# V turned to tokens in the features stage, and the scan's chunk loads at four places of a step (RWKV-7 block, one core)

## Chip, core and metric

The kernel runs on one core of one Trainium2 chip. The metric is the device time of one execution in microseconds, the median of the runs. Engines are named as in the profile: PE is TensorE (PEld its weight loads), DVE is VectorE, ACT is ScalarE, POOL is GpSimd, SP is SyncE, which only issues transfers here. ACTq and SPq are the DMA issues on ACT's and SP's instruction streams.

## What is computed

A model of two blocks in float32 over 512 main and 256 context tokens with 1024 channels: attention, an MLP, then the RWKV-7 mixer, more MLPs and attention variants. The change touches only the mixer's features and its scan. The scan, per head (16 heads of 64 channels), in both directions, the context tokens ahead of the main ones:

```python
def step(s, inp):
    r_t, w_t, k_t, v_t, a_t, b_t = inp
    sa = jnp.einsum('bhvk,bhk->bhv', s, a_t)
    s = s * w_t[:, :, None, :] + sa[..., None] * b_t[:, :, None, :] + v_t[..., None] * k_t[:, :, None, :]
    return s, jnp.einsum('bhvk,bhk->bhv', s, r_t)
...
s_fwd, yc_fwd = wkv_scan(rc, decc[0], kc, vc, nac, bc, zero, False)
s_bwd, yc_bwd = wkv_scan(rc, decc[1], kc, vc, nac, bc, zero, True)
_, y_fwd = wkv_scan(r, dec[0], k, v, na, b, s_fwd, False)
_, y_bwd = wkv_scan(r, dec[1], k, v, na, b, s_bwd, True)
```

## The kernel before

Every engine has a program written out by hand; each runs in order, and semaphores (`sig`, `wait_ge`) tie them. The stages follow one another: `feat_*` (features) computes r, decays, k, kk, b and v, `scan_*` runs the recurrence, `read_*` the readout.

**Features.** The last of its six products is V (`MIXES[5]`): 16 tiles, tile `t` being 128 channels (`m`) of the main segment (512 tokens, `s` = 0) or of the context (256 tokens, `s` = 1). PE computes a tile with 24 matmuls (L1271 to L1273), ACT copies it to SBUF (L1486), SP stores it, channels on partitions, as slot 6 of the scratch tensor `s_fe` (L1712), which holds decays, r, k, kk and b in the slots 0 to 5. The scan starts when all stores have landed (`scan_start`).

**Scan.** The 768 tokens are 12 chunks of 64: step `i` handles one chunk in direction 0 and one in direction 1, the first four steps the context chunks, where no output is wanted. Within a chunk the recurrence is solved in blocks: triangular products `g` of keys and queries (L1884), inverses of their 16 x 16 blocks (POOL, ahead of time), merges `q4`, `x4`, `q5`, `x5` to the 64 x 64 inverse (L1913, L1924, L1931, L1941), then `z` (L1953 for the part with V, L1964 for the part with the state `SS`), `u` (L1977), the new state `s` (L2000) and, in main steps, the output, `ys` (L1987) and `y` (L2009). `bt` (L1892) turns keys to tokens.

While step `i` is solved, chunk `i + 3` is prepared: DVE and ACT make its gates (L2162, L2163, L2045, L2046), DVE its products with them (`tilde`, L2180 to L2190, in two parts, "keys" and "queries"; the "queries" part waits for `ys` of step `i`), ACT the copy `b2` (L2052). PE's order within a step is that of `scan_order`: g(0), z, q4, g(1), x4, q5, bt, x5, v(0), ys, u, v(1), s, y, where (0) and (1) are the directions. PSUM banks are handed out in turn (`TURNS`, six banks).

**V in the scan.** `z`, `s` and `y` need V with tokens on partitions, in the half of the right-hand side `UV` (the profile calls it x, as it lies in the tensor X) that `u` doesn't fill. So each chunk of V is loaded into `VV` (L2065), PE transposes it with 8 transposes for each direction (`v`, L1901), and ACT copies it into `UV` with 4 copies for each (L2099, L2101). ACT also evacuates `z` (L2071), `u` (L2075, with DVE L2194 for the other half), `bt` (L2092) and `y` (L2087).

**Loads.** Chunk `i + 4`'s decays (L2059, 256 KB a direction) and its r, k, kk, b (L2060, 1 MB a direction, 768 KB for a context chunk) and V of chunk `i + 3` (L2065, 256 KB a direction) are issued by ACT in one place, at the end of a step. The tile name is late, the source s_fe.

**Inverses.** SP stores the blocks of chunk `i + 2` (`blocks_out`, L2333), brings them to POOL's layout (L2369), stores POOL's inverses (L2343, L2345) and loads them for PE (`loaded_t` L2353, `loaded_a` L2362, tile xa). All of SP's transfers are in order on its own queue, the profile's q1; ACT's are on q10.

Of the kernel before, what the change touches and what calls it, by code (L numbers as in the profile page):

```python
# [8 lines left out]
P = 128  # L9
# [8 lines left out]
TT = T + TC  # L18
# [139 lines left out]
def program(nc, ins, out_d, scratch):  # L158
# [1030 lines left out]
    FE, BON, YS = scratch["fe"], scratch["bon"], scratch["ys"]  # L1189
# [14 lines left out]
    NB = alloc(stF, [P, 24], name="nb")  # L1204
    stF.close()
# [11 lines left out]
    r_out, bon_out = sig("r_stored"), sig("bonus_stored")  # L1217
    unit_done["feat"] = ft_mm
# [33 lines left out]
    def feat_pe(e):  # L1252
# [104 lines left out]
        for t in range(16):  # L1357
            tile(5, *KV[t])
# [153 lines left out]
    def tm_free_v(e, t):  # L1512
        i = t % 12
        if t > 11:
            e.wait_ge(*tm_out[i].at("v", t - 12))
            if KV[t - 12][1] == 0:
                e.wait_ge(*ft_dv.at("bon", KV[t - 12][0]))
            return
# [10 lines left out]
    def feat_dve(e):  # L1529
# [118 lines left out]
        mix(5)  # L1648
        for t in range(16):
# [3 lines left out]
            else:  # L1653
                e.wait_ge(*ft_ac.at("evac", 5, m, s))
                e.wait_ge(*ft_ac.at("bonus", m))
                e.tensor_tensor(BS[:, m, :], BS[:, m, :], TM[t % 12][:, :], MUL).then_inc(*ft_dv.up("bon", m))

# [8 lines left out]
    def feat_sp(e):  # L1666
# [40 lines left out]
        for t in range(16):  # L1707
# [31 lines left out]
    VV = [[late(7200 + 1024 * d + 512 * j, 8, CH) for j in range(2)] for d in range(2)]  # L1739
# [48 lines left out]
    def late_free(e):  # L1788
        for d in range(2):
            e.wait_ge(*sn_dv[d].at("tilde", NCH - 1))  # L1790
            e.wait_ge(*sn_mm[d].at("v", NCH - 1, 1))

    def scan_order():

        for i in range(-2, NCH):
            now, new, next_ = i >= 0, i + 2 < NCH, 0 <= i + 1 < NCH
# [15 lines left out]
            if next_:  # L1812
                yield "v", (0,), i + 1, 2
# [4 lines left out]
            if next_:  # L1818
                yield "v", (1,), i + 1, 2
# [16 lines left out]
    def sbank_free(e, *tile):  # L1836
# [4 lines left out]
        elif SPLACE[tile] >= 6:  # L1841
            seg, d, i, k = TURNS[SPLACE[tile] - 6]
            if seg in ("bt", "v", "z", "u"):
                e.wait_ge(*sn_ac[d].at(seg, i, k))
            if seg not in ("bt", "v", "z"):
# [7 lines left out]
    def scan_start(e):  # L1853

        after(e, ft_mm, ft_ac, ft_dv, ft_po, r_out, bon_out, *tm_out)
# [14 lines left out]
    def scan_pe(e):  # L1870
# [25 lines left out]

        def v(d, i):
            e.wait_ge(*sn_v[d][i % 2].at(i))
            for hf in range(2):
                for j in range(4):  # L1900
                    x = e.transpose(sbank("v", d, i, hf)[0:64, j * P:j * P + P], VV[d][i % 2][:, 4 * hf + j, :], ID)  # L1901
                x.then_inc(*sn_mm[d].up("v", i, hf))
# [42 lines left out]
        def z(i):  # L1945
            for d in range(2):
                e.wait_ge(*sn_ac[d].at("v", i, 1))
# [65 lines left out]
        single = {"g": g, "bt": bt, "v": v, "s": s, "y": y}  # L2013
# [18 lines left out]
    def scan_act(e):  # L2032
# [20 lines left out]

        def load(d, i):

# [2006 lines left out]
```

## Time and profile before

| | |
|---|---|
| median of 3 runs | 3956.15 us (3955.01 to 3963.13) |
| the profiled execution | 3956.97 us, its span 3955.1 us |
| busy share of the span | PE 89%, DVE 53%, ACT 39%, POOL 6% |
| chain that ended last | PE 76%, DVE 10%, ACT 7%, issue 4%, DMA 2% |
| V tiles of the features stage | 1433 to 1501 us |
| scan | 1504 to 1934 us |

The span runs from the first to the last instruction. "Chain" is the work that ended last, followed back; "issue" in it is time for which the profile shows nothing that the engine waited for. The granted clock (PEclk) is 1.00 at 2.4 GHz and 0.50 at 1.2 GHz. A scan step has no mark of its own in the profile; here a period is counted from one `x5` (L1941) to the next.

### The profile page before, as it was taken

Reading aid. Unit: us, or ns where it says so; the run is one execution under the profiler, and the core shown is the slowest. Engines: PE = TensorE matmul, PEld = TensorE weight load, DVE = VectorE, ACT = ScalarE, POOL = GpSimd, SP = SyncE. Lnnn points to the kernel's source line nnn. Section 1 sums busy time; section 2 is a strip of 40 time slices with the busy share of each in tenths; the row PEclk is TensorE's granted clock in tenths of the full one; section 3 lists DMA queues with packets and bytes.
Section 4 is the critical chain, followed back from the end, with each engine's and each line's share of the span. In section 5 each row is a group of like instructions: output and inputs, shape, how many; then the busy total and the mean of one; then the engine's idle time right before and its main releaser. Section 6 shows DMA issues by size and latency. Waiting matters only on the chain.

```text
span 3955.1 us, 59928 instructions
## 1 busy us (share of the span) xinstructions
PE 3516.3 (89%) x24692; PEld 2766.8 (70%) x24692; DVE 2079.8 (53%) x3396; ACT 1534.9 (39%) x2762; POOL 241.9 (6%) x447
## 2 busy tenths in 40 slices
PE   6877899999967885778889999978999999799999
PEld 4644478888855665767568887756888666568886
DVE  4365453334476654766444545764444645544445
ACT  4466542222244642333433332534333434443334
POOL 0011000000000102334300000000000000000000
PEclk9989999999989986899899999978999999899999
DMA  4011113332114546766322223101222121022221
GB/s 193 32 65 64 60 61 137 118 139 86 54 67 123 158 115 170 175 168 151 121 85 96 96 96 106 54 35 59 95 98 96 70 78 54 32 80 96 86 101 59
DMA packets 294205, 378.48 MB, mean 96 GB/s; under 512 B 240432, under 2 KB 243376, under 8 KB 259248
## 3 DMA queue, kind: packets, MB, share of 16 engines
q1 hardware_dynamic: 280560, 328.78, 25.7%
q10 hardware_dynamic: 13376, 45.88, 3.2%
q8 instruction: 198, 3.24, 0.3%
q14 instruction: 71, 0.58, 0.0%
HBM read 330.56 MB, written 44.06 MB: 95 GB/s over the span
## 4 chain that ended last, share of the span: by engine, by line
PE 76%; DVE 10%; ACT 7%; issue 4%; DMA 2%; POOL 0%; SPq 0%; ACTq 0%; DVEq 0%; POOLq 0%
PE ps L257 18%; PE ps L258 18%; PE ps L259 18%; PE ps L776 2%; PE ps L1271 1%; PE ps L1272 1%; PE ps L1273 1%; DVE mx L1571 1%; ACT s L807 1%; PE ps L1913 1%; PE ps L339 1%; DVE wlo L249 1%; PE ps L766 1%; ACT whi L242 1%; PE ps L1884 1%
## 5 line engine op out<-in xcount | busy, mean ns | idle before, releaser
L242 ACT ACTIVATE whi<-panel 128x512 fp32r<-128x512 f32 (+1 forms) x519 | 437.3, 843 | 577.4 <-PE ps L259 574.8
L249 DVE TENSOR_TENSOR wlo<-panel,whi 128x512 fp32r<-128x512 f32 (+1 forms) x519 | 498.3, 961 | 290.5 <-ACT whi L242 281.1
L257 PE MATMUL ps<-dh,whi 128*128 128x512 f32 (+1 forms) x1280 | 474.2, 370 | 0.0
L258 PE MATMUL ps<-dh,wlo 128*128 128x512 f32 (+1 forms) x1280 | 471.3, 368 | 0.0
L259 PE MATMUL ps<-dl,whi 128*128 128x512 f32 (+1 forms) x1280 | 471.0, 368 | 0.0
L257 PE MATMUL ps<-xh,whi 128*128 128x512 f32 x1088 | 442.8, 407 | 25.1 <-DVE xl L2642 19.1
L258 PE MATMUL ps<-xh,wlo 128*128 128x512 f32 x1088 | 429.0, 394 | 0.0
L259 PE MATMUL ps<-xl,whi 128*128 128x512 f32 x1088 | 428.5, 394 | 0.0
L257 PE MATMUL ps<-hh,whi 128*128 128x512 f32 (+1 forms) x960 | 351.7, 366 | 26.3 <-DVE hl L460 26.2
L259 PE MATMUL ps<-hl,whi 128*128 128x512 f32 (+1 forms) x960 | 339.6, 354 | 0.0
L258 PE MATMUL ps<-hh,wlo 128*128 128x512 f32 (+1 forms) x960 | 339.3, 353 | 0.0
L1112 DVE TENSOR_TENSOR relu<-relu 128x512 f32<-128x512 f32 (+1 forms) x160 | 102.1, 638 | 367.5 <-ACT relu L1087 367.5
L257 PEld LDWEIGHTS ps<-dh,whi 128*128 128x128 f32 x1280 | 241.3, 189 | 46.7 <-issue 3.3
L259 PEld LDWEIGHTS ps<-dl,whi 128*128 128x128 f32 x1280 | 241.1, 188 | 40.7
L258 PEld LDWEIGHTS ps<-dh,wlo 128*128 128x128 f32 x1280 | 241.4, 189 | 40.2
L257 PEld LDWEIGHTS ps<-xh,whi 128*128 128x128 f32 x1088 | 207.4, 191 | 88.3 <-issue 23.0
L1087 ACT ACTIVATE relu<-ps 128x512 f32<-128x512 f32 (+1 forms) x160 | 88.7, 554 | 427.6 <-PE ps L259 427.6
L258 PEld LDWEIGHTS ps<-xh,wlo 128*128 128x128 f32 x1088 | 208.0, 191 | 45.8 <-issue 5.1
L259 PEld LDWEIGHTS ps<-xl,whi 128*128 128x128 f32 x1088 | 207.5, 191 | 44.5
L257 PEld LDWEIGHTS ps<-hh,whi 128*128 128x128 f32 x960 | 183.0, 191 | 67.9 <-issue 28.0
L258 PEld LDWEIGHTS ps<-hh,wlo 128*128 128x128 f32 x960 | 183.7, 191 | 27.3 <-issue 4.3
L259 PEld LDWEIGHTS ps<-hl,whi 128*128 128x128 f32 x960 | 183.2, 191 | 25.1
(539 smaller groups left out, 5966.7 us busy)
## 6 DMA issues: line engine op xcount, KB each, us to landing
panel<-in_w SPq DMA_DIRECT2D x248, 1024.0 KB, 4.8
late<-s_fe ACTq DMA_DIRECT2D x16, 1024.0 KB, 7.3
late<-s_fe ACTq DMA_DIRECT2D x48, 256.0 KB, 6.8
s_fe<-x SPq DMA_DIRECT2D x37, 256.0 KB, 2.7
late<-s_fe ACTq DMA_DIRECT2D x8, 768.0 KB, 6.8
s_fe<-x SPq DMA_DIRECT2D x40, 128.0 KB, 2.1
s_ia<-panel SPq DMA_DIRECT2D x24, 128.0 KB, 4.9
s_ia<-gg SPq DMA_DIRECT2D x24, 128.0 KB, 3.0
```

Of the source, the lines that this page charges most:

```text
L242: e.activation(unit(u)[0][:, 0:kc, :], w, ACT.Copy).then_inc(*w_hi.up(u))
L249: e.tensor_tensor(lo[:, 0:kc, :], w, hi[:, 0:kc, :].bitcast(F32), SUB).then_inc(*w_lo.up(u))
L257: e.matmul(out, hi[:, k, :], xh, start=k == 0, stop=False)
L258: e.matmul(out, lo[:, k, :], xh, start=False, stop=False)
L259: last = e.matmul(out, hi[:, k, :], xl, start=False, stop=k == kc - 1)
L339: i = e.matmul(ada_bank(n)[32 * j:32 * j + 32, 0:256], SCW[:, 2 * k:2 * k + 32], w[:, k * 256:k * 256 + 256], start=k < 4, stop=k > 3)
L766: x = e.transpose(B[4 + t % 2][:, i * P:i * P + P], S4[n % 3][:, i, j * P:j * P + P], ID)
L776: x = e.matmul(B[6][rows, :], VT[:, blocks[j - 2], 64 * g:64 * g + 64], PT[j - 2][:, :], start=j == 2, stop=j == nb + 1)
L807: e.activation(s[:, i, 0:nb * P], s[:, i, 0:nb * P], ACT.Exp, bias=sm[:, i, 1:2], accum_out=sm[:, i, 2:3]).then_inc(*at_ac.up("exp", n, i))
L1087: e.activation(r, B[t % 6][:, 0:n], ACT.Relu).then_inc(*self.ac.up("relu", f))
L1112: e.tensor_tensor(r, r, r, MUL).then_inc(*self.dv.up("sq", f))
L1271: e.matmul(out, hi[:, k, :], xh, start=k == 0, stop=False)
```

## The change

In the features stage PE turns each V tile with `turned`, one tile late, 4 transposes of 128 x 128 for a main tile and 2 for a context tile (48 in all), DVE copies the result to one of three buffers `VS`, and SP stores it with two DMAs (one for each half of the channels) into a new scratch tensor `s_vt` with tokens in rows. In the scan, V's transposes and ACT's copies are gone. ACT loads each direction's V with two DMAs of 128 KB straight into `UV`. The loads of a step now stand at four places of ACT's program: r, k, kk, b of direction 0 behind the `z` copies, those of direction 1 behind both directions' gates, V ahead of the `u` copies, the decays at the end. The first two are for chunk `i + 3`, where they were for `i + 4`.

```diff
-    FE, BON, YS = scratch["fe"], scratch["bon"], scratch["ys"]
+    FE, VTM, BON, YS = scratch["fe"], scratch["vt"], scratch["bon"], scratch["ys"]
...
@@ feat_pe
-        for t in range(16):
-            tile(5, *KV[t])
+        def turned(t):
+            m, s = KV[t]
+            e.wait_ge(*ft_ac.at("evac", 5, m, s))
+            if t > 1:
+                e.wait_ge(*ft_dv.at("vs", t - 2))
+            for j in range(BOTH[s][1] // P):
+                x = e.transpose(B[4 + t % 2][:, j * P:j * P + P], TM[t % 12][:, j * P:j * P + P], ID)
+            x.then_inc(*ft_mm.up("turned", t))
+
+        for t in range(17):
+            if t < 16:
+                tile(5, *KV[t])
+            if t > 0:
+                turned(t - 1)
@@ feat_dve, behind the bonus of tile t
+            e.tensor_copy(VS[t % 3][:, 0:nb, :], B[4 + t % 2][:, 0:nb * P].rearrange("p (b n) -> p b n", n=P)).then_inc(
+                *ft_dv.up("vs", t))
@@ feat_sp
-            e.wait_ge(*ft_ac.at("evac", 5, m, s))
-            e.dma_start(fe_dst(6, m, BOTH[s]), TM[t % 12][:, 0:n].rearrange(
-                "p (c t) -> p c t", t=CH)).then_inc(*tm_out[t % 12].up("v", t, by=16))
+            o = BOTH[s][0]
+            e.wait_ge(*ft_dv.at("vs", t))
+            for par in range(2):
+                e.dma_start(VTM[par, o:o + n, m * CH:m * CH + CH].rearrange("(b p) n -> p b n", p=P),
+                            VS[t % 3][:, 0:n // P, par * CH:par * CH + CH]).then_inc(
+                                *vs_out[t % 3].up(*((t,) if par else (t, "even")), by=16))
@@ scan_order
-            if next_:
-                yield "v", (0,), i + 1, 2
...
-            if next_:
-                yield "v", (1,), i + 1, 2
@@ scan_pe, z
-                e.wait_ge(*sn_ac[d].at("v", i, 1))
+                e.wait_ge(*sn_v[d][i % 2].at(i))
@@ scan_act
+        def load_decays(d, i):
+            if i > 0:
+                e.wait_ge(*sn_dv[d].at("tilde", i - 1))
+            e.dma_start(LD[d][:, 4 * d, :, :], FE[CHUNKS[d][i], :, 5 * d, :, :]).then_inc(*sn_d[d].up(i, by=16))
+
         def load(d, i):
-
             c, first = CHUNKS[d][i], 1 if CHUNKS[d][i] < 8 else 2
             if i > 0:
                 e.wait_ge(*sn_dv[d].at("tilde", i - 1))
-            e.dma_start(LD[d][:, 4 * d, :, :], FE[c, :, 5 * d, :, :]).then_inc(*sn_d[d].up(i, by=16))
             e.dma_start(LD[d][:, first - d:5 - d, :, :], FE[c, :, first:5, :, :]).then_inc(*sn_ld[d].up(i, by=16))

         def load_v(d, i):
             if i > 1:
-                e.wait_ge(*sn_mm[d].at("v", i - 2, 1))
-            e.dma_start(VV[d][i % 2][:, :, :], FE[CHUNKS[d][i], :, 6, :, :]).then_inc(*sn_v[d][i % 2].up(i, by=16))
+                chunk_done(e, d, i - 2)
+            for par in range(2):
+                c = CHUNKS[d][i]
+                e.dma_start(UV[d][i % 2][half(1 - par), par:16:2, :], VTM[par, c * CH:c * CH + CH, :].rearrange(
+                    "t (h n) -> t h n", n=CH)).then_inc(*sn_v[d][i % 2].up(*((i,) if par else (i, "even")), by=16))
...
-        load(0, 0)
-        load(1, 0)
+        load_decays(0, 0)
+        load_decays(1, 0)
         for i in range(-3, NCH):
...
             if next_:
+                load(0, i + 3)
                 gates(0, i + 3)
                 gates(1, i + 3)
+                load(1, i + 3)
...
             if 0 <= i + 1 < NCH:
-                if i > 0:
-                    chunk_done(e, 0, i - 1)
-                    chunk_done(e, 1, i - 1)
-                v(0, i + 1)
+                load_v(0, i + 1)
+                load_v(1, i + 1)
             for d in range(2):
                 if i >= 0:
                     u(d, i)
-            if 0 <= i + 1 < NCH:
-                v(1, i + 1)
             if next_:
                 b2(1, i + 3)
             if i + 4 < NCH:
-                load(0, i + 4)
-                load(1, i + 4)
-            if 0 <= i + 3 < NCH:
-                load_v(0, i + 3)
-                load_v(1, i + 3)
+                load_decays(0, i + 4)
+                load_decays(1, i + 4)
```

On PE, in a main step, from `x5` to the first rows of `s`, before:

```order
L1941 MATMUL ps<-xt,qq 64x64 [waits scan_dve1]
L1941 MATMUL ps<-xt,qq 64x64 x15
L1901 MATMUL ps<-cst,late 64x128 [waits scan_v0_0,scan_act0]
L1901 MATMUL ps<-cst,late 64x128 x7
L1987 MATMUL ps<-ar,ss 64x64 [waits scan_act1,scan_act0]
L1987 MATMUL ps<-ar,ss 64x64 x31
L1977 MATMUL ps<-zz,xt 64x64 [waits scan_dve0,scan_act1,scan_act0,scan_dve1]
L1977 MATMUL ps<-zz,xt 64x64 x31
L1901 MATMUL ps<-cst,late 64x128 [waits scan_v1_0,scan_dve1,scan_dve0]
L1901 MATMUL ps<-cst,late 64x128 x7
L2000 MATMUL ps<-x,bt 64x64 [waits scan_dve0,scan_act0]
L2000 MATMUL ps<-x,bt 64x64 x15
```

The same place now (L1959 is `x5`, L2005 `ys`, L1995 `u`, L2018 `s`):

```order
L1959 MATMUL ps<-xt,qq 64x64 [waits scan_dve1]
L1959 MATMUL ps<-xt,qq 64x64 x15
L2005 MATMUL ps<-ar,ss 64x64 [waits scan_act1,scan_act0]
L2005 MATMUL ps<-ar,ss 64x64 x31
L1995 MATMUL ps<-zz,xt 64x64 [waits scan_dve0,scan_act1,scan_act0,scan_dve1]
L1995 MATMUL ps<-zz,xt 64x64 x31
L2018 MATMUL ps<-x,bt 64x64 [waits scan_dve0,scan_act0,scan_act1]
L2018 MATMUL ps<-x,bt 64x64 x15
```

Both groups of 8 transposes are gone; `ys` follows `x5`, and `s` follows `u`.

On ACT, in a main step, from the `u` copies to the end of the loads, before (L2075 `u`, L2099 and L2101 V, L2052 `b2`, the DMAs as named above):

```order
L2075 ACTIVATE x<-ps 64x8x64 [waits scan_mm1]
L2099 ACTIVATE x<-ps 64x4x64 [waits scan_mm1]
L2101 ACTIVATE x<-ps 64x4x64
L2099 ACTIVATE x<-ps 64x4x64 [waits scan_mm1]
L2101 ACTIVATE x<-ps 64x4x64
L2052 ACTIVATE late<-late 128x8x64 [waits scan_mm1,scan_dve1]
L2059 DMA late<-s_fe 128x512 [waits scan_dve0]
L2060 DMA late<-s_fe 128x2048
L2059 DMA late<-s_fe 128x512 [waits scan_dve1]
L2060 DMA late<-s_fe 128x2048
L2065 DMA late<-s_fe 128x512 [waits scan_mm0]
L2065 DMA late<-s_fe 128x512 [waits scan_mm1]
```

Now, from `b2` of direction 0 to the decay loads (L2070 `b2`, L2088 the V loads, L2099 `u`, L2075 the decay loads):

```order
L2070 ACTIVATE late<-late 128x8x64 [waits scan_mm0,scan_dve0]
L2088 DMA x<-s_vt 64x8x64 [waits scan_mm0]
L2088 DMA x<-s_vt 64x8x64
L2088 DMA x<-s_vt 64x8x64 [waits scan_mm1]
L2088 DMA x<-s_vt 64x8x64
L2099 ACTIVATE x<-ps 64x8x64 [waits scan_mm0]
L2099 ACTIVATE x<-ps 64x8x64 [waits scan_mm1]
L2070 ACTIVATE late<-late 128x8x64 [waits scan_mm1,scan_dve1]
L2075 DMA late<-s_fe 128x512 [waits scan_dve0]
L2075 DMA late<-s_fe 128x512 [waits scan_dve1]
```

And the other two places, at the beginning of the next step (L2095 `z`, L2063 and L2064 the gates, L2081 r, k, kk, b):

```order
L2095 ACTIVATE zz<-ps 128x512 [waits scan_mm0]
L2095 ACTIVATE zz<-ps 128x512 [waits scan_mm1]
L2081 DMA late<-s_fe 128x2048 [waits scan_dve0]
L2063 ACTIVATE late<-late 128x520 [waits scan_dve0]
L2064 ACTIVATE late<-late 128x520
L2063 ACTIVATE late<-late 128x520 [waits scan_dve1]
L2064 ACTIVATE late<-late 128x520
L2081 DMA late<-s_fe 128x2048 [waits scan_dve1]
```

Six issues in a row have become two behind the `b2` of direction 1, two around the gates, and four ahead of the `u` copies.

## Rows read from the trace of the kernel before

**Rows 1.** Windows by period; us, busy time and count of each engine, PEclk, DMA share, GB/s
```profile
1579.89:1613.84 33.95, 25.29 (x688) 23.46 (x689) 19.06 (x41) 10.48 (x23) 10.46 (x31) 0.75 0.73 173
...
1643.07:1671.31 28.24, 22.60 (x690) 20.60 (x692) 23.81 (x44) 10.82 (x23) 12.27 (x31) 0.94 0.73 188
1671.31:1700.75 29.44, 21.73 (x688) 20.00 (x689) 21.71 (x42) 10.35 (x22) 12.00 (x31) 0.94 0.68 173
1700.75:1734.81 34.06, 27.12 (x818) 25.00 (x820) 23.35 (x44) 11.91 (x25) 11.98 (x31) 0.90 0.70 173
1734.81:1768.19 33.38, 25.26 (x816) 23.52 (x817) 22.73 (x42) 11.44 (x24) 12.74 (x31) 0.90 0.67 170
1768.19:1802.89 34.70, 27.17 (x816) 24.91 (x817) 23.43 (x43) 11.57 (x25) 12.53 (x31) 0.85 0.64 161
1802.89:1836.30 33.41, 25.17 (x817) 23.47 (x817) 23.87 (x43) 11.54 (x25) 12.68 (x31) 0.90 0.69 177
1836.30:1863.65 27.35, 23.52 (x818) 21.75 (x820) 22.33 (x38) 9.85 (x21) 12.41 (x31) 1.00 0.53 109
```

**Rows 2.** Chain that ended last: start us, us, what
```profile
1736.82 0.99 PE ps L1901 x8
...
1751.40 4.37 issue
...
1819.43 4.96 issue
```

**Rows 3.** Windows of 4 us around that stall
```profile
1748.00:1752.00 4.00, 3.19 (x142) 2.83 (x139) 3.90 (x9) 1.65 (x3) 3.22 (x11) 1.00 1.06 397
1752.00:1756.00 4.00, 0.23 (x4) 0.22 (x4) 0.74 (x2) 0.03 (x1) 2.03 (x6) 0.69 0.97 313
1756.00:1760.00 4.00, 4.00 (x86) 3.88 (x85) 1.96 (x4) 1.65 (x3) 0.00 (x0) 0.50 0.90 115
```

**Rows 4.** Timeline of ACT in the same step
```profile
1735.81 0.63 ACT L2052 ACTIVATE late<-late 128x512 f32<-128x512 f32 x1
...
1741.09 1.07 ACT L2075 ACTIVATE x<-ps 64x512 f32<-64x512 f32 x2 [2.02 <-PE ps L1977]
...
1747.31 1.02 ACTq L2065 DMA_DIRECT2D late<-s_fe  x2
```

**Rows 5.** Timeline of DVE in the same step
```profile
1740.01 0.71 DVE L2185 TENSOR_TENSOR ar<-late 128x512 f32<-128x512 f32 x1 [2.45 <-PE ps L1987]
...
1742.07 1.30 DVE L2194 COPY x<-ps 64x512 f32<-64x512 f32 x2
```

**Rows 6.** DMA queues, 1520 to 1932 us: packets, MB, share of 16 engines; one issue with median us to landing
```profile
q1 hardware_dynamic: 153776, 31.99, 39.3%
q10 hardware_dynamic: 9624, 33.15, 22.9%
q8 instruction: 73, 1.20, 1.2%
...
in<-s_ia SPq DMA_DIRECT2D x12, 128.0 KB, 4.6
```

**Rows 7.** Timeline of SP's queue: issues
```profile
1721.19 4.21 SPq L2345 DMA_DIRECT2D s_it<-rt  x1
...
1736.95 2.31 SPq L2362 DMA_DIRECT2D xa<-s_it  x2
```

**Rows 8.** Chain that ended last, transfers in it
```profile
1501.44 1.95 DMA s_fe<-x
...
1529.40 10.16 DMA in<-s_ia
...
1589.53 11.87 DMA xa<-s_it
```

**Rows 9.** Windows of the V tiles in the features stage, and 128 x 128 transposes of the attention stage in the chain
```profile
1433.00:1501.40 68.40, 67.37 (x372) 58.31 (x372) 17.64 (x20) 15.23 (x25) 0.00 (x0) 0.95 0.31 90
...
249.98 0.59 PE ps L766 x4
```

More of the change, by code:

```diff
@@ L1204, in program @@
     NB = alloc(stF, [P, 24], name="nb")
+    VS = [alloc(stF, [P, 4, P], name="vs") for _ in range(3)]
     stF.close()
@@ L1217, in program @@
     r_out, bon_out = sig("r_stored"), sig("bonus_stored")
+    vs_out = [sig(f"v{i}_stored") for i in range(3)]
     unit_done["feat"] = ft_mm
@@ L1648, in feat_dve, with turned @@
         mix(5)
+        def turned(t):
+            m, s = KV[t]
+            nb = BOTH[s][1] // P
+            e.wait_ge(*ft_mm.at("turned", t))
+            if t > 2:
+                e.wait_ge(*vs_out[t % 3].at(t - 3))
+            e.tensor_copy(VS[t % 3][:, 0:nb, :], B[4 + t % 2][:, 0:nb * P].rearrange("p (b n) -> p b n", n=P)).then_inc(
+                *ft_dv.up("vs", t))
         for t in range(16):
@@ L1656, in feat_dve @@
                 e.tensor_tensor(BS[:, m, :], BS[:, m, :], TM[t % 12][:, :], MUL).then_inc(*ft_dv.up("bon", m))
+            if t > 0:
+                turned(t - 1)
+        turned(15)
     def feat_pool(e):
@@ L1738, in program @@
     EM = [late(6160 + 520 * d, 8, CH + 1) for d in range(2)]
-    VV = [[late(7200 + 1024 * d + 512 * j, 8, CH) for j in range(2)] for d in range(2)]
     BK = [late(9248 + 1536 * d, 8, 3, CH) for d in range(2)]
@@ L1790, in late_free @@
             e.wait_ge(*sn_dv[d].at("tilde", NCH - 1))
-            e.wait_ge(*sn_mm[d].at("v", NCH - 1, 1))
+            e.wait_ge(*sn_mm[d].at("bt", NCH - 1))
     def scan_order():
         for i in range(-2, NCH):
-            now, new, next_ = i >= 0, i + 2 < NCH, 0 <= i + 1 < NCH
+            now, new = i >= 0, i + 2 < NCH
             if new:
@@ L1842, in sbank_free @@
             seg, d, i, k = TURNS[SPLACE[tile] - 6]
-            if seg in ("bt", "v", "z", "u"):
+            if seg in ("bt", "z", "u"):
                 e.wait_ge(*sn_ac[d].at(seg, i, k))
-            if seg not in ("bt", "v", "z"):
+            if seg not in ("bt", "z"):
                 e.wait_ge(*sn_dv[d].at(seg, i, k))
@@ L1853, in scan_start @@
     def scan_start(e):
-        after(e, ft_mm, ft_ac, ft_dv, ft_po, r_out, bon_out, *tm_out)
+        after(e, ft_mm, ft_ac, ft_dv, ft_po, r_out, bon_out, *(x for i, x in enumerate(tm_out) if i % 4 < 3), *vs_out)
     def blocks(t):
@@ L1895, in bt @@
             x.then_inc(*sn_mm[d].up("bt", i))
[L1897 to L1902, printed above, removed]
         def q(seg, i):
@@ L2093, in bt @@
                     *sn_ac[d].up("bt", i, par))
-        def v(d, i):
-            for hf in range(2):
-                src = sbank("v", d, i, hf)[0:64, :].rearrange("p (j a c) -> p j a c", j=4, a=2)
-                e.wait_ge(*sn_mm[d].at("v", i, hf))
-                e.activation(UV[d][i % 2][0:64, 8 * hf + 1:8 * hf + 8:2, :], src[:, :, 1, :], ACT.Copy).then_inc(
-                    *sn_ac[d].up("vo", i, hf))
-                e.activation(UV[d][i % 2][64:128, 8 * hf:8 * hf + 8:2, :], src[:, :, 0, :], ACT.Copy).then_inc(
-                    *sn_ac[d].up("v", i, hf))
-        load(0, 0)
-        load(1, 0)
+        load_decays(0, 0)
+        load_decays(1, 0)
         for i in range(-3, NCH):
@@ L4046 @@
     scratch = {
-        "fe": nc.dram_tensor("s_fe", (12, P, 7, 8, CH), dt, kind="Internal").ap(),
+        "fe": nc.dram_tensor("s_fe", (12, P, 6, 8, CH), dt, kind="Internal").ap(),
+        "vt": nc.dram_tensor("s_vt", (2, TT, 8 * CH), dt, kind="Internal").ap(),
         "at": nc.dram_tensor("s_at", (8, P, TT), dt, kind="Internal").ap(),
```

4 lines of the change are left out of this document (2 added, 2 removed).

## Prediction

> **What bounds the kernel now.** The chain that ended last is mostly PE, so I looked at the two stretches that the change touches. In the features stage's V tiles PE is busy 67.37 of 68.40 us [rows 9]: whatever PE gets to do there is paid in full. The scan is another matter. Cut into periods from `x5` to `x5` [rows 1], its four full main periods take 34.06, 33.38, 34.70 and 33.41 us, 135.55 together. The period that follows them has as many matmuls (818) and takes 27.35 us. It differs in what is loaded: no chunk is left to fetch but the last V, the DMA share is 0.53 where it was 0.64 to 0.70, and the clock is 1.00 where it was 0.85 to 0.90. DVE has 38 operations in it for 42 to 44 and is busy about 1 us less, so a full period without what the others suffer would be about 28 us.
>
> What they suffer is in the chain: "issue" of 4.37 us at 1751.40 and 4.96 us at 1819.43 [rows 2]. Between 1752 and 1756 PE ran four matmuls, and the profile shows nothing that it waited for [rows 3]. ACT's chunk loads, 3 MB, go out just before, the last at 1747.31 to 1748.33 [rows 4]; the DMA engines are at shares of 1.06 and 0.97 with 397 and 313 GB/s just then, and after the stall PE has a clock of 0.50, its 1.2 GHz level, for 4 us [rows 3]. PE's instructions come by DMA too: the queue "instruction" q8 brought 1.20 MB in 73 packets in the scan [rows 6], 16 KB each. My reading is that PE runs dry because such a packet stands behind the burst of loads. That is inferred from the coincidence, not shown.
>
> **What the change costs in the features stage.** 48 transposes of 128 x 128 on a full PE. V's transposes in the scan take 0.99 us for 8 [rows 2], 0.124 us each; the attention stage's, of the new ones' shape, 0.59 us for 4, 0.148 us [rows 9]. That is 6.0 to 7.1 us; I take 6.5. ACT's copies, DVE's new copies (about 0.65 us, as 1.30 us for two of L2194 [rows 5]) and SP's stores lie beside PE, which is the only full engine there (DVE 17.64, ACT 15.23 of 68.40 us [rows 9]). The last tile adds its own tail before the scan may start: two transposes 0.3, a DVE copy 0.5, one more DMA issue with the semaphores 1.2, so about 2.0 us ahead of the landing, which is now 1.95 us [rows 8] and stays. Together **+8.5 us** (7 to 11).
>
> **What leaves the scan.** In a main step v(0), 0.99 us, stands between `x5` and `ys` [rows 2]. DVE idles 2.45 us for `ys`, then makes the queries, the `u` copies and direction 1's products before it can add to the state [rows 5]; so all of that moves up by the 0.99 us. v(1) lies beside DVE's `u` copies and gives nothing. In context steps there is no `ys`, and DVE follows `x5` anyway: nothing. Seven main steps prepare a next V: **-7 us** (-4 to -12, if v(1) and ACT's eight copies count at times). Nothing new takes v(0)'s place on PE.
>
> **What the spread gives.** (a) The four full main periods: 135.55 us against 4 x 27.35 = 109.4 is 26.2 us at the most. Two loads of 1 MB still go out right behind `z`, where SP also stores POOL's inverses, so I don't count on all of it: 60%, **-15.7 us** (0 to -26.2). (b) The first period, 33.95 us, ends its wait with a transfer of xa that took 11.87 us to land [rows 8] behind the same burst. With at most 1 MB ahead of it in place of 3 MB I give that period the 28.24 us of an undisturbed context period [rows 1], about **-6 us** (0 to -8). (c) The other context periods: 29.44 against 28.24 us [rows 1], and one more of its kind, **-2 us** (0 to -3). (d) At the scan's start POOL's first input took 10.16 us to land [rows 8], where 4.6 us is usual [rows 6]; it stood behind the burst of step -2. The loads of direction 1 now go out later there, behind the gates, and DVE's products wait for them, but the chain runs through POOL: **-4 us** (+2 to -5.6).
>
> **What the new V loads cost.** Bytes stay the same, 512 KB a step, but pieces go from 2 KB to 256 B, from 256 of them a step to 2048. At q10's rate (33.15 MB in 22.9% of 16 engines x 412 us, 22 GB/s an engine) and at q1's, which are such packets and smaller (31.99 MB in 39.3%, 12 GB/s) [rows 6], 0.5 MB takes 1.5 or 2.6 us of all 16 engines: 1.1 us more in a step whose DMA work is about 23 us (0.69 x 33.41 [rows 1]). Hidden at 28 us a period, though the share rises to about 0.85; this is one reason for the 60%. V is issued some 10 us before `z` needs it, and lands in about 5.
>
> The Trainium skill speaks against this part: its page "DMA: Bandwidth & Descriptors", section "Specifications", has 512 B as the least transfer for line rate. The two rates above agree in direction, 12 against 22 GB/s; the sum would not change by it, since the loads lie beside other work.
>
> **Sum.** 8.5 - 7 - 15.7 - 6 - 2 - 4 = -26.2 us. It is made against the profiled execution (3956.97 us, span 3955.1), which is 0.8 us above the median; on the median 3956.15 that gives **3930 us**.
>
> **Rivals.**
> *The stall isn't the burst's.* Then spreading gives nothing, (a) to (d) are 0, and 8.5 - 7 leaves 3958 us. For it: the period of 28.24 us has the same loads and hardly a stall, at a DMA share of 0.73 [rows 1]. Against it: the one main period without loads is the one without a stall. A mixed form of it is that total DMA work decides, not its shape: the same 23 us of it in a shorter period; then a quarter is won and the time is 3950 us. Chance of both 0.24.
>
> The Trainium skill has a rule that is on this rival's side: "Runtime: NRT & Kernel Launch", section "Instruction fetch mechanics", says that an engine fetches its instructions in blocks of 16 KiB over a DMA queue of its own and that this is mostly hidden. The size agrees with the 16 KB packets of q8; whether it stays hidden here is what the change tries.
>
> *Slower: ACT's V issues hold up the `u` copies.* ACT is free of `b2` at 1736.44, and four DMA issues now stand ahead of `u`. DVE's `u` copies end at 1743.37 [rows 5], 1 us sooner now, so ACT's (1.07 us [rows 4]) may start at 1741.3 at no cost: 4.9 us for four issues, 1.2 us each. SP issues such DMAs (64 partitions, 256 B pieces) at 2.31 us for two, in just this place [rows 7]; the L2065 issues take 0.51 us [rows 4]. It fits, barely. What is queued behind is ACT's `u`, then PE's `s`, DVE's state and all of the next step. Over 11 steps the gain of 26.2 us is used up when the four take 7.3 us, 1.8 us each; with the 2.1 us each that half of a slow issue of 4.21 us would be [rows 7] the delay is 3.5 us a step, 38 in all, and the time 3968 us. Chance 0.13.
>
> *All of the stalls go.* 8.5 - 7 - 26.2 - 8 - 3 - 5.6: 3915 us. For it: nothing in a step is then over 1 MB. Chance 0.13.
>
> **How the numbers follow.** The forecast, with a range of its own of 3920 to 3944 us, has 0.50. The range for 8 in 10 goes from the case without stalls to the first rival: 3912 to 3958 us. A change of 0.2%, 8 us, is about what this kernel's measurement can tell. Faster by more: 0.50 + 0.13 and a part, 0.07, of the first rival, 0.70. Within 0.2%: 0.18. Slower: 0.12.
>
> **What the profile after would show.** Right: main periods of 28 to 30 us, the granted clock 0.95 or more in them, no "issue" above 2 us behind `z`; `ys` straight after `x5`; the V tiles' stretch 6 to 7 us longer; POOL's first input within 6 us of its issue; four V issues of up to 1.2 us with ACT's `u` copy not released late. Wrong: stalls of 4 us still there, merely moved behind the two loads of 1 MB; DVE's keys waiting for those loads, which are now issued a step later than before; `z` waiting for V's transfer; or `s` released by ACT's `u` copy.

## The result and the profile after

| | before | after |
|---|---|---|
| median | 3957.26 us (3951.01 to 3972.08, 16 runs) | 3948.27 us (3938.07 to 3952.18, 16 runs) |
| ratio to before, 95% interval | | 0.997 [0.9961, 0.9979] |
| the profiled execution, its span | 3956.97, 3955.1 us | 3942.68, 3940.9 us |

The change is 0.3% faster, 12 us by the ratio, under half of the 26 us of the forecast. Timed once more later on (experiment 10) its ratio was 0.9979 [0.9966, 0.9992].

The periods from `x5` to `x5` (L1959 now) of the kernel after, as in [rows 1]; columns us, then PE, PEld, DVE, ACT and POOL busy with counts, PEclk, DMA share, GB/s:

```profile
1590.43:1617.36 26.93, 20.94 (x672) 19.97 (x673) 19.07 (x41) 7.56 (x15) 10.50 (x31) 0.87 0.89 193
...
1704.73:1740.27 35.54, 25.50 (x801) 24.03 (x801) 23.18 (x43) 8.74 (x17) 11.19 (x31) 0.86 0.85 170
1740.27:1770.97 30.70, 22.72 (x804) 21.44 (x801) 23.49 (x43) 9.21 (x17) 12.24 (x31) 0.94 0.85 174
1770.97:1800.89 29.92, 23.54 (x804) 21.88 (x801) 22.48 (x43) 8.56 (x17) 10.68 (x31) 0.94 0.89 193
1800.89:1832.46 31.57, 23.84 (x801) 22.62 (x801) 22.65 (x43) 8.64 (x17) 11.57 (x31) 0.89 0.83 183
1832.46:1859.10 26.64, 22.69 (x803) 21.50 (x801) 20.56 (x38) 6.38 (x12) 10.27 (x31) 0.94 0.66 115
```

The four full main periods are 127.7 us together, where they were 135.55 [rows 1], and no two are alike. Not shown are the other three context periods, 27.67, 31.98 and 27.72 us. ACT has 8 operations less in each, PE 16, as the change says. The DMA share has gone from 0.64 to 0.70 up to 0.83 to 0.89.

The stalls are still there. Three of the chain that ended last, start us, us, what:

```profile
1733.32 3.37 issue
...
1744.00 1.62 issue
...
1825.76 2.78 issue
```

From 1560 us to the readout the chain has 18 such stalls of 1.2 us or more, 37.3 us together; before it had 14, 39.7 us, among them those of [rows 2]. They are shorter, and more. Two stalls of the kernel before, 3.83 us at 1905.83 and 3.48 us at 1912.65, lie behind the last chunk load: SP issues 5 MB for the readout from 1900.83 on, and the DMA engines are at a share of 0.95 to 1.02. The forecast didn't price them, and the change doesn't touch their cause. One of the stalls of the kernel after came before the 35.54 us period was half over; first the chain there, then windows of 4 us around it:

```profile
1711.05 0.71 PE ps L2018 x17
1711.76 2.21 issue
1713.97 2.08 PE ps L2018 x33
```

```profile
1708.00:1712.00 4.00, 2.40 (x125) 2.15 (x114) 3.32 (x7) 1.07 (x2) 0.00 (x0) 1.00 1.30 184
1712.00:1716.00 4.00, 2.03 (x38) 2.03 (x40) 2.86 (x8) 0.63 (x1) 0.31 (x1) 0.59 1.19 135
1716.00:1720.00 4.00, 4.00 (x81) 3.93 (x77) 2.41 (x3) 0.60 (x1) 3.38 (x8) 0.55 0.79 170
```

This is [rows 3] again in another place: PE stops in the middle of `s` (L2018) without a wait, and then runs at a granted clock of 0.55 to 0.59. But the DMA engines move 135 to 184 GB/s here, where it was 397: at a share of 1.2 to 1.3 they are as full with small pieces as they were with the megabytes. What they carry is SP's transfers of POOL's inverses and the new V loads, of which ACT's timeline shows the issues (ACTq, L2088):

```profile
1705.26 0.55 ACTq L2088 DMA_DIRECT2D x<-s_vt  x1
...
1705.85 0.80 ACTq L2088 DMA_DIRECT2D x<-s_vt  x1
...
1706.69 1.32 ACTq L2088 DMA_DIRECT2D x<-s_vt  x2
1709.71 1.07 ACT L2099 ACTIVATE x<-ps 64x512 f32<-64x512 f32 x2 [3.07 <-PE ps L1995]
```

The four issues end at 1708.01, and the `u` copies (L2099) at 1709.71 had been waiting for PE's `u`, not for them.

In the features stage the chain gives the transposes of main tiles, then the tail of the last tile up to the scan's first instruction on ACT (L2052):

```profile
1455.00 0.44 PE ps L1365 x4
...
1464.02 0.44 PE ps L1365 x4
```

```profile
1510.14 0.43 DVE vs L1670
1510.66 0.51 SPq L1741
1511.21 0.54 SPq L1746
1511.79 0.45 SPq L1741
1512.28 1.87 DMA s_vt<-vs
1514.39 0.36 ACT L2052
```

A pair of tiles takes 9.02 us. The DMA queues from 1520 to 1932 us, as in [rows 6]:

```profile
q1 hardware_dynamic: 154279, 35.31, 45.8%
q10 hardware_dynamic: 32118, 35.40, 30.0%
q8 instruction: 72, 1.18, 1.2%
```

### The profile page after: what moved, and what is told of

Its sections match the earlier page's. It is cut to its first block, busy times and chain, and to the rows that moved or that the text cites. A ratio compares the mean times of both kernels' runs of the same rounds, so it can differ in the third digit from the quotient of the medians.

```text
span 3940.9 us, 59593 instructions
## 1 busy us (share of the span) xinstructions
PE 3490.1 (89%) x24548; PEld 2746.6 (70%) x24548; DVE 2084.0 (53%) x3412; ACT 1500.2 (38%) x2666; POOL 234.0 (6%) x447
## 4 chain that ended last, share of the span: by engine, by line
PE 76%; DVE 10%; ACT 7%; issue 4%; DMA 2%; POOL 0%; SPq 0%; ACTq 0%; DVEq 0%; POOLq 0%
PE ps L257 18%; PE ps L258 18%; PE ps L259 18%; PE ps L776 2%; PE ps L1273 1%; ACT s L807 1%; PE ps L1275 1%; PE ps L1274 1%; DVE mx L1585 1%; PE ps L339 1%; PE ps L766 1%; DVE wlo L249 1%; ACT whi L242 1%; DVE xml L1569 1%; PE ps L2611 1%
## 5 line engine op out<-in xcount | busy, mean ns | idle before, releaser
L257 PE MATMUL ps<-hh,whi 128*128 128x512 f32 (+1 forms) x960 | 352.5, 367 | 26.3 <-DVE hl L460 26.2
L259 PEld LDWEIGHTS ps<-hl,whi 128*128 128x128 f32 x960 | 183.7, 191 | 25.3
```

The costliest lines, as they stand in the source:

```text
L257: e.matmul(out, hi[:, k, :], xh, start=k == 0, stop=False)
L259: last = e.matmul(out, hi[:, k, :], xl, start=False, stop=k == kc - 1)
```

## The experiments

Each ratio is to the kernel before, on the same chip, with its 95% interval. "Main" is the sum of the four full main periods of the profiled execution, "load-free" the period after them, "stalls" the sum of the chain's "issue" rows of 1.2 us or more from 1560 us to the readout. The last three columns come from one execution each. The sum of the stalls doesn't rank the times: it is lower in experiments 2 and 7 than in faster kernels.

| | median us | ratio | main | load-free | stalls |
|---|---|---|---|---|---|
| before | | | 135.55 | 27.35 | 39.7 |
| after | 3948.27 | 0.997 [0.9961, 0.9979] | 127.7 | 26.64 | 37.3 |
| 1 spread, V loads early | 3956.55 | 0.9987 [0.9976, 0.9998] | 134.2 | 33.28 | 33.6 |
| 2 V part alone | 3960.68 | 1.0 [0.9991, 1.001] | 129.1 | 30.66 | 32.2 |
| 3 wide V pieces | 3944.78 | 0.9963 [0.9949, 0.9977] | 126.7 | 30.46 | 37.0 |
| 4 small r, k, kk, b loads | 3944.62 | 0.996 [0.9948, 0.9972] | 125.5 | 29.78 | 31.6 |
| 5 spread alone | 3948.52 | 0.9971 [0.9961, 0.9982] | 130.8 | 28.95 | 37.5 |
| 6 more bursts | 3972.32 | 1.0027 [1.0018, 1.0035] | 137.1 | 34.28 | 49.9 |
| 7 wide, V loads late | 3951.52 | 0.9974 [0.9961, 0.9987] | 129.0 | 26.29 | 27.1 |
| 8 small xt and xa loads too | 3934.64 | 0.9932 [0.9919, 0.9945] | 119.4 | 28.18 | 20.6 |
| 9 spread in halves | 3944.56 | 0.9959 [0.9944, 0.9974] | 127.2 | 30.51 | 36.3 |
| 10 the change again | 3949.02 | 0.9979 [0.9966, 0.9992] | 127.0 | 29.75 | 40.6 |
| 11 wide again | 3943.61 | 0.9957 [0.9943, 0.9971] | 127.5 | 26.93 | 32.7 |
| 12 wide and halves | 3952.34 | 0.9979 [0.9966, 0.9992] | 131.1 | 30.80 | 36.2 |

The theory at the outset was that of the forecast: bursts of loads keep PE's instructions waiting, so taking them apart gives the stalls back. Its rivals were that the stalls are not the bursts', and that the small pieces of the new V loads cost what the spread gains.

**1 and 5, the spread alone.** The kernel before with the loads at the change's places (for both), and V's loads in front of ACT's V and `u` copies (1) or at the end of the step, as before (5).

```diff
             if next_:
+                load(0, i + 3)
                 gates(0, i + 3)
                 gates(1, i + 3)
+                load(1, i + 3)
...
+            load_v(0, i + 3); load_v(1, i + 3)      # 1: here; 5: behind the decays
...
-                load(0, i + 4)
-                load(1, i + 4)
+                load_decays(0, i + 4)
+                load_decays(1, i + 4)
```

> The kernel before with the loads at the four places of a step alone: V keeps its slot, its load in 2 KB pieces (now where the changed kernel has its V loads), PE's 8 transposes a direction and ACT's copies; the features stage is the old one. Theory (the V part gives little and costs some 10 us in the features stage plus new stalls behind V's 256 B pieces): 15 to 28 us less than the kernel before, so 3930 to 3942 us, faster than the changed kernel; granted clock over 0.95 in main periods and no stall behind x5. Rival (the spread gives little, the changed kernel's gain comes from V's transposes having left the scan): within 5 us of the kernel before.

> The kernel before with the loads of r, k, kk and b behind the z copies and behind the gates, the decays and V at the end of the step. It differs from e1_spread in the place of the V loads alone: they no longer stand ahead of ACT's V and u copies. Theory (in e1_spread the spread's gain was eaten by ACT's order, 13.7 us of ACT's V copies and 6.0 us of its u copies having entered the chain): 8 to 14 us less than the kernel before, ACT's V copies back to about 1 us of the chain. Rival (the spread itself gives nothing while V is transposed in the scan): within 4 us of the kernel before, like e1_spread.

Experiment 5 is the whole gain of the change, 0.9971, without its V part. Experiment 1, which differs by the place of two DMA issues, keeps less than half of it, far from the 15 to 28 us expected. Its chain shows why:

```profile
1714.84 1.01 PE ps L1901 x8
...
1715.87 0.33 ACTq L2068
...
1716.32 0.38 ACT x L2102
...
1717.52 0.38 ACT x L2104
...
1717.92 0.60 ACT x L2078
...
1718.61 1.40 PE ps L2000 x30
```

The V issue of direction 1 (L2068) takes only 0.33 us, but it may not start before PE has read the buffer that it fills: `load_v` waits for the transposes v(1) (L1901), which PE does behind `u`. Direction 0's V copies (L2102, L2104) and the `u` copy (L2078) follow in ACT's order, and PE's `s` (L2000) waits for the last of them. Summed over the scan, 13.7 us of the chain are such V copies and 6.0 us `u` copies, where the kernel before has 0.7 and 2.7. So the loss comes from this experiment's own wait, not from the time that issues take, which is what the forecast feared; the change's V loads wait for a chunk finished long before (`chunk_done`).

**2, the V part alone.** The change with the decays, r, k, kk and b loaded together at the step's end again.

```diff
-                load(0, i + 3)
...
-                load(1, i + 3)
...
                 load_decays(0, i + 4)
+                load(0, i + 4)
                 load_decays(1, i + 4)
+                load(1, i + 4)
```

> The changed kernel with all loads of decays, r, k, kk and b at the end of the step again, for chunk i + 4; V is turned in the features stage and loaded straight into the right-hand sides. Theory: slower than the kernel before by 3 to 15 us (10 us in the features stage, 7 us won by v(0), new stalls behind V's small pieces, and the old stall behind z still there). Rival (V's removal is what gains): 5 to 12 us less than the kernel before.

1.000, which neither the theory nor the rival had: what the features stage pays, the scan gives back, and no more. With the 11.5 us of experiment 5 it adds up to the 12 us of the change.

**3 and 11, wide pieces.** The change with the right-hand sides ordered by the parity of the head, so that a half of V lands in rows of 2 KB. Experiments 10 and 11 ran beside each other.

```diff
+    def uvh(h):
+        return 8 * (h % 2) + h // 2
...
-                e.dma_start(UV[d][i % 2][half(1 - par), par:16:2, :], VTM[par, c * CH:c * CH + CH, :].rearrange(
+                e.dma_start(UV[d][i % 2][half(1 - par), 8 * par:8 * par + 8, :], VTM[par, c * CH:c * CH + CH, :].rearrange(
```

> The changed kernel with the right-hand sides ordered by the parity of the head, so that each V load writes 2 KB pieces (64 of them in a DMA of 128 KB, where there were 512 of 256 B); nothing else differs. Theory (the pieces' size makes the stalls of 1.6 to 2.2 us behind x5 and lifts the DMA share to 0.85): 6 to 15 us less than the changed kernel, DMA share of a main period back to about 0.73, and no stall near the u copies. Rival (the stalls come from the total of bytes, or from SP's transfers alone): within 3 us of the changed kernel.

> The changed kernel itself, beside the two others of this call on one chip. 0.997 as measured first; its profile tells how far the stalls and periods of one execution differ from those of another of the same kernel, which I expect to be up to 5 us in the scan.

> The changed kernel with the right-hand sides in the order of head parity, so that V lands in pieces of 2 KB, beside the changed kernel on the same chip. If the small pieces cost something that can be measured, it is 0.001 or more below the changed kernel's ratio, with intervals that hardly touch; if 1 us of DMA time a step is hidden, the two are equal within 0.001.

The queues from 1520 to 1932 us, of experiment 10 and of experiment 11:

```profile
q10 hardware_dynamic: 31896, 34.69, 30.2%
...
x<-s_vt ACTq DMA_DIRECT2D x48, 128.0 KB, 5.7
```

```profile
q10 hardware_dynamic: 10761, 35.66, 28.2%
...
x<-s_vt ACTq DMA_DIRECT2D x48, 128.0 KB, 4.4
```

Two thirds of the packets are gone, a V load lands in 4.4 us for 5.7 (4.7 in the first profiled execution of the change), and 2.0% of 412 us, 8.2 us of all 16 engines, or 0.75 us in each of 11 steps, are saved. The ratio is 0.0022 lower than that of the change beside it and was 0.0007 lower the first time. Both point to a cost of the small pieces of 3 to 9 us, less than the missing gain, but the intervals overlap both times, so it isn't shown.

**7, wide, V loads behind the `u` copies.**

```diff
+            for d in range(2):
+                if i >= 0:
+                    u(d, i)
             if 0 <= i + 1 < NCH:
                 load_v(0, i + 1)
                 load_v(1, i + 1)
-            for d in range(2):
-                if i >= 0:
-                    u(d, i)
```

> e3_wide with the V loads behind ACT's u copies rather than ahead of them, some 3 us later and clear of part of SP's loads of xt and xa. Theory (stalls follow where transfers pile up): the stalls near u get smaller, 2 to 6 us less than e3_wide, unless z begins to wait for V. Rival (only the total counts): within 2 us of e3_wide.

0.9974, not better than with the loads ahead (0.9963 and 0.9957), where the theory had 2 to 6 us less. The order brings a wait of its own: V now comes too late for `z` in some steps, and its transfers stand in the chain three times, 18.1 us together, the longest with 8.96 us at 1898.97. So experiment 7 doesn't tell what the issues ahead of `u` cost. The chain of the kernel after does: ACT's `u` copies are 1.3 us of it in the scan, where the kernel before has 2.7.

**4 and 8, how much there is to gain.** The kernel before with r, k, kk and b of chunks 5 to 11 cut to an eighth (4), and SP's loads of the inverses (xt, xa) cut to an eighth from chunk 2 on as well (8). Both leave out transfers alone; the engines do the same work on whatever data is there. Neither takes them all away: in the four full main periods q10 still moves 5.24 MB for 12.58 in both, and in smaller pieces (6528 packets for 3456), and q1 moves 6.28 MB for 10.00 in experiment 8.

```diff
+            hd = 8 if i < 5 else 1
+            e.dma_start(LD[d][:, first - d:5 - d, 0:hd, :], FE[c, :, first:5, 0:hd, :]).then_inc(*sn_ld[d].up(i, by=16))
...
# 8 alone, in loaded_t; the same in loaded_a
+                hd = 8 if i < 2 else 1
+                    e.dma_start(XT[d][i % 2][side(par, d), 0:hd, :], heads((IT, IR)[d], d, par)[:, 0:hd, :]).then_inc(
```

> The kernel before, where the loads of r, k, kk and b of the chunks 5 to 11 bring one of the eight pairs of heads (128 KB a direction in place of 1 MB), so that the other heads compute with what the chunks before left. It leaves out transfers only. Theory (the stall behind z and the low clock after it come from the burst of loads): the periods of 33.4 to 34.7 us fall to 27 to 29 us, the whole to 3922 to 3935 us. Rival (the stall has another cause): within 5 us of the kernel before.

> e4_small (the big loads of the chunks 5 to 11 cut to one of eight pairs of heads) where SP's loads of the inverses, xt and xa, are cut to an eighth from step 2 on too: 896 KB a step and some 3600 pieces of 256 B fewer. It leaves out transfers only. Theory (what is left of the stalls in e4_small, 31.6 us, comes from SP's small pieces): stalls of the steps 2 to 9 fall below 6 us in all, periods to 26 to 28 us, 8 to 20 us less than e4_small. Rival (the stalls that remain are PE's own, no matter what is transferred): within 3 us of e4_small.

The first and the last of experiment 4's four full main periods (30.05 and 32.56 us lie between), then of experiment 8's (29.42 and 30.39 us between):

```profile
1703.33:1733.20 29.87, 25.38 (x816) 23.36 (x816) 24.15 (x43) 11.66 (x25) 12.66 (x31) 0.94 0.59 125
...
1795.81:1828.80 32.99, 24.91 (x817) 23.21 (x817) 23.89 (x43) 11.55 (x25) 12.69 (x31) 0.95 0.59 125
```

```profile
1697.70:1726.61 28.91, 25.35 (x816) 23.30 (x816) 23.35 (x43) 11.73 (x25) 12.83 (x31) 0.94 0.50 103
...
1786.42:1817.13 30.71, 25.50 (x820) 23.93 (x817) 23.58 (x43) 11.50 (x25) 12.78 (x31) 0.89 0.48 99
```

With small bursts a main period is 31.4 us in the mean, and the kernel 0.4% or 16 us faster. With small loads of the inverses too it is 29.9 us, and the kernel 0.7% or 27 us faster. Both expectations of the periods (27 to 29 and 26 to 28 us) missed: not one of the eight reaches the 27.35 us of the reference, and experiment 8 keeps 9.6 us of stalls in its four main periods. And experiment 4's chain still has these:

```profile
1750.33 3.55 issue
...
1812.36 4.13 issue
```

A stall of 4 us needs no burst of ACT's. The remaining transfers of that kernel, most of them SP's, are enough.

**6, are the stalls the transfers' at all?** The kernel before, with three transfers of 1 MB each from DRAM to DRAM, issued by ACT behind the V tiles 5 and 9 of the features stage, and again at the end of scan steps 8 and 9.

```diff
+    def burst(e, key):
+        for n in range(3):
+            if n == 0 and dummy.n:
+                e.wait_ge(*dummy.now())
+            e.dma_start(scratch["dm"][n], ins["w"][n]).then_inc(*dummy.up(key, n, by=16))
...
+            if t in (5, 9):
+                burst(e, ("feat", t))
...
+            if i in (8, 9):
+                burst(e, ("scan", i))
```

> The kernel before with four extra bursts of three DMAs of 1 MB from DRAM to DRAM, which nothing in the program waits for: ACT issues two among the V tiles of the features stage (behind tiles 5 and 9) and two at the loads' place of the scan's steps 8 and 9, where the kernel before has only V's load or none. Theory (PE runs out of instructions behind a burst; in the V tiles it takes some 12 matmuls in 2 us of 512 columns and so has long spare, in the scan some 60): no stall and an unchanged period of 8.34 us among the V tiles, but stalls of 2 to 5 us with nothing waited for in the two scan steps, 4 to 12 us in all. Rival (a burst slows PE itself, by the memory's ports or by power): V tiles' periods longer too. Rival (the stalls have nothing to do with transfers): no new stall in either place.

First the two windows behind the first burst in the V tiles, then the evacuations there (ACT, L1494), and then the windows around one in the scan:

```profile
1462.00:1466.00 4.00, 4.00 (x20) 3.29 (x19) 1.23 (x1) 0.91 (x1) 0.00 (x0) 1.00 0.79 271
1466.00:1470.00 4.00, 4.00 (x31) 3.80 (x30) 0.69 (x1) 0.68 (x2) 0.00 (x0) 1.00 1.57 548
```

```profile
1458.70 0.60 ACT L1494 ACTIVATE x<-ps 128x512 f32<-128x512 f32 x1 [4.13 <-PE ps L1273]
...
1467.04 0.60 ACT L1494 ACTIVATE x<-ps 128x512 f32<-128x512 f32 x1 [4.13 <-PE ps L1273]
```

```profile
1888.00:1892.00 4.00, 2.75 (x103) 2.54 (x98) 2.24 (x5) 1.20 (x2) 3.37 (x9) 1.00 0.80 279
1892.00:1896.00 4.00, 1.11 (x35) 1.11 (x35) 0.00 (x0) 0.00 (x0) 2.98 (x11) 0.66 0.89 285
1896.00:1900.00 4.00, 3.00 (x98) 2.66 (x92) 0.00 (x0) 1.08 (x2) 0.00 (x0) 0.50 0.83 154
```

In the V tiles 548 GB/s do nothing: PE is busy for all of the 8 us, and the evacuations stay 8.34 us apart. There PE starts 51 matmuls in 8 us, and not one packet of its instructions (q8) starts between 1461 and 1477 us. In the scan, where it starts 103 in 4 us, a burst that moves less, 285 GB/s, stops it for 4.14 us and leaves a clock of 0.50. The chain has four stalls in these two steps, 10.9 us together, where the kernel before has two, 3.5 us, and the two periods grow from 27.3 and 29.0 to 34.3 and 32.8 us. The whole kernel is 0.27% slower, 11 us. So transfers do stall PE in the scan, and the same burst doesn't in the V tiles.

**9 and 12, finer.** Experiment 5 with r, k and kk, b of a direction issued apart, 512 KB each, at four places, and V's loads behind ACT's `y` copies rather than ahead of them, a second difference (9); and the same split in the kernel of experiment 3 (12), the version to which the runs before it pointed.

```diff
-                load(0, i + 3)
+                load(0, i + 3, 0)
                 gates(0, i + 3)
+                load(0, i + 3, 1)
                 gates(1, i + 3)
-                load(1, i + 3)
+                load(1, i + 3, 0)
             if new:
                 bt(0, i + 2)
+            if next_:
+                load(1, i + 3, 1)
+            if new:
                 bt(1, i + 2)
...
# 9 alone
+            for d in range(2):
+                if is_main(i):
+                    y(d, i)
             if 0 <= i + 3 < NCH:
                 load_v(0, i + 3)
                 load_v(1, i + 3)
-            for d in range(2):
-                if is_main(i):
-                    y(d, i)
```

> The kernel before with its chunk loads spread finer, V still transposed in the scan: r, k and kk, b of each direction apart, 512 KB each (256 KB for a context chunk's first), at four places (behind z, between the two gates, behind both, between the two bt copies), the decays at the end, V behind the y copies. No place issues more than 512 KB. If it is the size of a burst that makes the stalls, most of the 37.5 us of them that the spread with 1 MB bursts still had go, and the time is 3935 to 3942 us, 0.995 or less. If the stalls follow the transfers wherever they lie, of which SP's small pieces are the larger part, the time is that of the coarser spread, 0.996 to 0.998. It can also lose: a few more issues on ACT and keys that come later, 1.000.

> The version to which the runs point: V turned in the features stage and landing in pieces of 2 KB (0.996 in two runs), with r, k and kk, b of each direction issued apart at four places, 512 KB each (0.9959 with V still transposed in the scan, against 0.9971 for 1 MB each). If the two gains are of different things, small pieces and the size of a burst, they add: 0.994 to 0.995, 3935 to 3940 us. If both only relieve the same DMA queues, the time is that of either alone, 0.996.

Halves alone give 0.9959, where whole loads gave 0.9971, and that is as low as anything that does the full work. The intervals overlap, and its stalls sum up to 36.3 us for 37.5: if it gains, it is not by having fewer of them. Together with wide pieces it gives 0.9979, worse than both of the cases expected, so the two don't add. In the profiled executions 8.5 of the 13.6 us between experiments 12 and 11 lie behind the scan (2026.4 us for 2017.9), where the two kernels are the same, and what the rest is stays open. Experiments 9 and 11, both at 0.996, beat the kernel before; beside the change on the same chip (experiment 10) they are 4.5 and 5.4 us faster in the median, with intervals that overlap.

## Why the forecast was wrong in size

**The V part was right.** Forecast were 8.5 us for the features stage. A pair of V tiles takes 9.02 us in place of 8.34, 5.4 us for eight pairs where 6.5 were taken: the four transposes take 0.44 us, not 0.59. From PE's last product to the scan's start it is now 5.4 us (1508.95 to 1514.39) and was 3.1, so 2.3 us for the tail (2.0 taken). Together 7.7 us; from ACT's first copy of a V tile to the scan's start it is 71.3 us for 64.3, 7.0 more. For the scan -7 us were forecast, and experiment 2, where both meet, gives 1.000 against a forecast of +1.5 us, within its interval of 4 us to either side; the -7 us were not measured by themselves. The four V issues took 2.75 us from 1705.26 to 1708.01, where 4.9 were allowed.

**The mechanism was right.** That transfers stall PE in the scan is shown by experiment 6. That PE is short of instructions in a stall is shown by the packets of q8, whose starts and durations are in the trace. Here is the stall of [rows 2] at 1751.40; first the queues from 1746 to 1753 us, in which no packet of q8 starts, then q8 from 1753 to 1754 us, then the chain:

```profile
q10 hardware_dynamic: 543, 2.56, 101.7%
q14 instruction: 1, 0.01, 0.4%
```

```profile
q8 instruction: 1, 0.02, 6.1%
```

```profile
1751.40 4.37 issue
1755.77 0.48 PE ps L1964 x3
```

The packet starts at 1753.36 and takes 0.97 us (6.1% of 16 engines for 1 us), 8.4 us after the one before it, where one in 5.2 us is the mean (26 in the four full main periods). PE goes on 1.44 us after its end. This is no exception: of the 214 stalls of 1.2 us or more in the scans of all 14 profiled executions, 204 end 1.2 to 1.7 us after the end of a packet of q8, where a moment picked at random lies so in 9% of cases. So nearly all of these stalls are waits for a late packet of instructions.

What makes packets late is mostly, but not only, full DMA engines. Of 362 packets before whose start the engines had a share of 0.8 or more for 4 us, 150 (41%) ended such a stall, of 2.5 us in the mean; of the 600 others 53 (9%), of 1.75 us. The V tiles hardly put this to the test: only three packets of q8 start in the 68.4 us of [rows 9]. The Trainium skill says, "Runtime: NRT & Kernel Launch", section "Instruction fetch mechanics", that this fetch is mostly hidden. In the V tiles the trace agrees: the one packet fetched beside a burst of experiment 6, at 1478.50 us, costs PE nothing. In the scan it doesn't, with 1.2 to 5 us at a time, and there the measurement decides.

**Step (a) failed, in its reference and in its share.** It priced the stalls as 135.55 - 4 x 27.35 = 26.2 us and counted on 60%, 15.7 us. The 27.35 us came from one period of one execution. In 13 profiled executions (all but that of experiment 6) this period takes 26.29 to 33.28 us, and the median is 29.75. These are different kernels, but the changed kernel gave 26.64 and 29.75, and the one with wide pieces 30.46 and 26.93. So the reference was a good draw; against the median the sum is 16.6 us. It isn't that SP had less to do there: q1 has 12250 packets in this period and 13340 in the one ahead of it. And the forecast's argument that the one main period without loads is the one without a stall left out the two periods behind it, which have no chunk load at all and stalls of 3.5 and 7.3 us.

What smaller bursts are worth is measured by experiment 4: 16 us for the whole kernel, 10 in the four periods. The spread alone (experiment 5) brings 11.5 us for the whole kernel and 4.7 in the four periods, where 15.7 were forecast. That is about half of what experiment 4 has there, not 60% of 26.2 us: the transfers are not taken away, they only start elsewhere, and packets are late there too.

**Steps (b) to (d).** (b), -6 us: the first period went from 33.95 to 26.93 us, in experiment 10 to 27.49; with the spread alone to 30.20. The transfer of xa behind which the period waited [rows 8] takes 4.96 us for 11.87, but 7.74 with the spread alone, where the period keeps about half of the gain. (c), -2 us: it didn't come; the three other context periods take 87.4 us where they took 86.9, and 90.8 in experiment 10. (d), -4 us: it didn't come either, in part by the very cost named beside it. From the scan's start to the first `x5` it is 76.0 us, where it was 75.8. The chain of the kernel after shows POOL's first input:

```profile
1537.88 5.26 DMA s_ia<-gg
...
1543.16 4.08 DMA in<-s_ia
```

It lands in 4.08 us for 10.16 [rows 8]. But it is issued 28.8 us after the scan's start (1514.39), where that was 25.3 (1529.40 less 1504.07), as DVE's products wait for loads that now stand behind the gates. The rest is lost where SP stores POOL's inverses (s_it), 6.55 us for 3.86.

**The forecast's own signs.** `ys` straight after `x5`, POOL's input within 6 us and no late `u` copy came, and the V tiles' stretch grew by about 5 us for 6 to 7. Main periods of 28 to 30 us (29.92 to 35.54), a clock of 0.95 (0.86 to 0.94) and the end of stalls above 2 us did not, and the keys waiting for their loads, a sign of being wrong, did at the scan's start.

**Where the profiled 14.2 us are** (in brackets experiment 10's 9.8): start of the scan +10.3 (+7.2), of which 3.3 (0.2) were there before the first V tile was copied, to the first `x5` +0.2 (+0.3), first period -7.0 (-6.5), other context periods +0.5 (+3.8), main -7.8 (-8.5), load-free -0.7 (+2.4), from there to the readout -6.1 (-6.1), behind the scan -3.6 (-2.4). The last two were not forecast and are not the change's: from that `x5` to the readout the kernel before took 70.8 us, but the twelve other executions without extra bursts 64.7 to 67.6, experiments 1 and 2, as slow as it in the median, 64.7 and 65.3 of them; and behind the scan the 14 executions differ by up to 9.7 us. That much hangs on the one execution against which all was priced.

**The rivals.** That total DMA work decides and not its shape was given 3950 us, and this is where the time fell. It is half true: experiment 9, with the same bytes in smaller bursts, is at 0.996, but experiment 8, which takes bytes away, at 0.993. That ACT's V issues hold up `u` is refuted for the change, by the timeline above and by the 1.3 us of ACT's `u` copies in its chain. That stalls have nothing to do with the bursts is refuted by experiment 6; that some come without one is shown by experiment 4. That all stalls go was far off: 37.3 of 39.7 us are left, as the loads share the DMA engines with SP's small pieces wherever they go. Cutting the loads of xt and xa to an eighth saves another 11 us (experiment 8 against 4), and the V loads in 256 B pieces added to the engines' load: q10 took 30.0% where it took 22.9% [rows 6], and 25.6% with the spread alone. The Trainium skill's least transfer of 512 B for line rate, "DMA: Bandwidth & Descriptors", section "Specifications", agrees in direction with experiment 11: 28.2% for 30.2% with pieces of 2 KB.

## What to carry to other kernels

A period that looks undisturbed in one execution is a draw, not a floor: before it becomes the reference of a sum, compare the like periods, and take the suspected transfers away in a run. Where PE stops in the middle of equal matmuls without a wait, count the packets of its instruction queue: a gap in them ahead of the stall tells that it ran out of instructions. Spreading transfers moved such stalls to other places; what brought the most here was to have fewer bytes to transfer (16 and 27 us). Before a DMA issue is moved on a compute engine, look at what it waits for: everything behind it in that engine's order waits as well.

## What was not expected of the hardware

- PE goes on 1.2 to 1.7 us after the end of a 16 KB packet of instructions in 204 of 214 stalls. Such a packet is needed every 5.2 us in the scan and about every 22 us in the V tiles.
- The same kind of burst is free at 51 matmuls in 8 us (548 GB/s, DMA share 1.57, no stall) and costs 4.14 us at once where 103 start in 4 us (285 GB/s).
- Stalls don't need high traffic: 135 to 184 GB/s at a DMA share of 1.2 to 1.3, in small pieces, stop PE as 397 GB/s do [rows 3].
- Between two executions of one kernel the same period differs by 3.1 and 3.5 us (26.64 and 29.75, 30.46 and 26.93), while medians of whole runs repeat within about 1 us (3948.27 and 3949.02, 3944.78 and 3943.61).
